# Folds of the modulation one group later, one weight split and one root moved, x asked for elsewhere, long score and mask products

## The edit

The fold of each modulation piece is put one group later. The split of the first gate unit is put before evacuation 17 in place of 15. ScalarE asks for x after it has copied the first modulation piece out, and takes the norms before the third piece in place of the fourth. The scores of a step are taken by one long product for each key head over the neighbouring blocks, a short one for the last block, and a long mask product whose middle part is zero; the second key head's scores of the windowed attention start on a bank of their own. After the input groups ScalarE evacuates the first gate group before the root of the norms, and takes the first exponentials before the third gate group.

```diff
@@ -84,9 +84,9 @@
 
 
 SPLIT_AT = {-(-5 * u // 2): u + 1 for u in range(U_GATE - 1)}
-SPLIT_AT[15] = U_GATE
+SPLIT_AT[17] = U_GATE
 MOD_AT = {3 + 4 * i: i for i in range(MOD2)}
-FOLD_AT = {5 + 4 * i: i for i in range(MOD2)}
+FOLD_AT = {6 + 4 * i: i for i in range(MOD2)}
 KA_AT = {25 + 2 * t: t for t in range(NT)}
 
 
@@ -231,7 +231,7 @@
         den = sb("den", [128, 2])
         rden = sb("rden", [128, 2, 2])
         identr = sb("identr", [128, 128], f32r)
-        maskr = sb("maskr", [128, 2, 128], f32r)
+        maskr = sb("maskr", [128, 384], f32r)
 
         with ExitStack() as first:
             def sa(name, shape, dt=f32, scope=first):
@@ -286,7 +286,7 @@
 
         psf = ps.rearrange("p b n -> p (b n)")
         turned_at = lambda v: 1536 + (512 * (v % 2) if pair(v // 2)[1] == 0 else 0)
-        s_pair = psf[:, 0:1792].rearrange("p (k c) -> p k c", k=2)
+        s_pairs = (psf[:, 0:2048].rearrange("p (k c) -> p k c", k=2), psf[:, 0:1792].rearrange("p (k c) -> p k c", k=2))
 
         ring_ready = [sem(f"ring_ready{s}") for s in range(RING)]
         half_ready = [[sem(f"half_ready{s}{h}") for h in range(2)] for s in range(RING)]
@@ -831,22 +831,32 @@
                         pe.wait_ge(side_free, l * NSIDE + SIDE["ka", NT - 1] + 2)
                     if j == NP // 2:
                         pe.wait_ge(side_free, l * NSIDE + SIDE["kc", NT - 1] + 2)
-                    for i, b in enumerate(blocks):
+                    s_pair, n = s_pairs[br], len(blocks)
+                    own = max(n - 1, 1)
+
+                    def part(kv, i, size, start):
+
+                        r, b = slice(64 * kv, 64 * kv + 64), blocks[i]
+                        return nc.tensor.matmul(s_pair[:, kv, 128 * i:128 * i + 128 * size],
+                                                qoT[r, 3 * br + g, 128 * t:128 * t + 128],
+                                                kT[r, br, 128 * b:128 * b + 128 * size], start=start, stop=True,
+                                                skip_group_check=True)
+
+                    last = part(0, 0, own, True)
+                    if own == 4:
+                        part(1, 0, 1, True).then_inc(bank_shared, 1)
+                        part(1, 1, 3, True)
+                        pe.wait_ge(bank_shared, l * NS * 3 + j - NP // 2 + 1)
+                    else:
+                        last = part(1, 0, own, True)
+                    if n > 1:
                         for kv in range(2):
-                            r = slice(64 * kv, 64 * kv + 64)
-                            if i == 4 and kv == 0:
-                                pe.wait_ge(bank_shared, l * NS * 3 + j - NP // 2 + 1)
-                            last = nc.tensor.matmul(s_pair[:, kv, 128 * i:128 * i + 128],
-                                                    qoT[r, 3 * br + g, 128 * t:128 * t + 128],
-                                                    kT[r, br, 128 * b:128 * b + 128], start=i <= kv, stop=True,
-                                                    skip_group_check=True)
-                        if i == 0 and len(blocks) == 5:
-                            last.then_inc(bank_shared, 1)
-                        if br == 0 and t < NS and b in (t - 1, t + 1):
-                            for kv in range(2):
-                                nc.tensor.matmul(s_pair[:, kv, 128 * i:128 * i + 128], identr[:, :],
-                                                 maskr[:, 0 if b < t else 1], start=False, stop=True,
-                                                 skip_group_check=True)
+                            last = part(kv, n - 1, 1, False)
+                    if br == 0 and t < NS:
+                        lo = 0 if t else 128
+                        for kv in range(2):
+                            last = nc.tensor.matmul(s_pair[:, kv, 0:128 * own], identr[:, :], maskr[:, lo:lo + 128 * own],
+                                                    start=False, stop=True, skip_group_check=True)
                     last.then_inc(s_done, 1)
 
                 def turn(v):
@@ -1111,11 +1121,6 @@
             act.wait_ge(cond_in, 32)
             nc.scalar.activation(condrow, condrow, ACT.Silu).then_inc(cond_silu, 1)
             act.wait_ge(cond_ready, 1)
-            arrived(act, 0, ("first", 1))
-            for t in range(NS):
-                act.dma_start(x[:, t], A["x_sample"][0, 128 * t:128 * t + 128]).then_inc(x_in[t], 16)
-            act.dma_start(x[:, NS], A["x_prompt"][0]).then_inc(x_in[NS], 16)
-            act.dma_start(rope[:, :, :, :], A["rope"]).then_inc(rope_in, 16)
             for l in range(DEPTH):
                 def square(i, t):
 
@@ -1167,10 +1172,16 @@
                     nc.scalar.activation(modraw[:, :], ps[:, 0, 0:4 * KB], ACT.Copy).then_inc(col1_ready, 1)
 
                 if l == 0:
-                    for c in range(MOD1):
-                        if c == MOD1 - 1:
-                            norms()
-                        first_part(0, c)
+                    first_part(0, 0)
+                    arrived(act, 0, ("first", 1))
+                    for t in range(NS):
+                        act.dma_start(x[:, t], A["x_sample"][0, 128 * t:128 * t + 128]).then_inc(x_in[t], 16)
+                    act.dma_start(x[:, NS], A["x_prompt"][0]).then_inc(x_in[NS], 16)
+                    act.dma_start(rope[:, :, :, :], A["rope"]).then_inc(rope_in, 16)
+                    first_part(0, 1)
+                    norms()
+                    first_part(0, 2)
+                    first_part(0, 3)
                     first_cols(0)
                 else:
                     split(0)
@@ -1242,12 +1253,12 @@
                 act.wait_ge(sq_used, l * 3 + 2)
                 act.wait_ge(side_done, l * NSIDE + SIDE["ka", NT - 1] + 1)
                 nc.scalar.activation(sqa, y[:, :, CQ:CQ + 512], ACT.Square).then_inc(sq_ready, 1)
-                root(NT + 1, rs100[:, :, 8:20], st100[:, :, 8:20])
 
                 def exps(j, kv):
 
                     t, br, g, blocks = pair(j)
                     n, b, v = 128 * len(blocks), j % 2, 2 * j + kv
+                    s_pair = s_pairs[br]
                     act.wait_ge(nm_ready, l * NP + j + 1)
                     if l or v >= 2:
                         act.wait_ge(pt_done, l * UNITS + v - 1)
@@ -1298,7 +1309,13 @@
                     elif kind == "kc":
                         qk_out(1, i)
 
-                for j in range(NP + 1):
+                extra("gate", 0)
+                root(NT + 1, rs100[:, :, 8:20], st100[:, :, 8:20])
+                extra("gate", 1)
+                for kv in range(2):
+                    exps(0, kv)
+                extra("gate", 2)
+                for j in range(1, NP + 1):
                     for kind, i in FILL[j][0]:
                         extra(kind, i)
                     if j < NP:
@@ -1411,7 +1428,9 @@
             nc.vector.tensor_reduce(fold[:, :], ident.rearrange("p (j s) -> p s j", j=4), axis=AX.X, op=ALU.add
                                     ).then_inc(fold_ready, 1)
             nc.vector.tensor_copy(identr[:, :], ident[:, :])
-            nc.vector.tensor_copy(maskr[:, :, :], mask[:, :, :]).then_inc(round_ready, 1)
+            nc.vector.tensor_copy(maskr[:, 0:128], mask[:, 0])
+            nc.vector.tensor_scalar(maskr[:, 128:256], ident[:, :], 0.0, None, ALU.mult)
+            nc.vector.tensor_copy(maskr[:, 256:384], mask[:, 1]).then_inc(round_ready, 1)
             steps = [0]
             TT, TS, STT = nc.vector.tensor_tensor, nc.vector.tensor_scalar, nc.vector.scalar_tensor_tensor
             for l in range(DEPTH):
@@ -1584,7 +1603,7 @@
                     n, b = 128 * len(blocks), j % 2
                     of = lambda a: a.rearrange("p (k g) -> p k g", k=2)[:, :, g]
                     dve.wait_ge(s_done, l * NP + j + 1)
-                    link(nc.vector.tensor_reduce(mx[:, b], s_pair[:, :, 0:n], axis=AX.X, op=ALU.max))
+                    link(nc.vector.tensor_reduce(mx[:, b], s_pairs[br][:, :, 0:n], axis=AX.X, op=ALU.max))
                     if br == 0:
                         link(STT(nm[:, b], mx[:, b], -SCALE, of(nsink), ALU.mult, ALU.min))
                         TT(eb[:, b], nm[:, b], of(sink), ALU.add).then_inc(nm_ready, 1)
```

## What the kernel has to compute

```python
def trunk_layer(x, cond, P, l, ctx):
    mod = (jax.nn.silu(cond) @ P['w_mod'][l] + P['b_mod'][l])[:, None, :]
    sh1, sc1, g1, sh2, sc2, g2 = jnp.split(mod, 6, axis=-1)
    h = rmsnorm(x, P['norm1_g'][l]) * (1 + sc1) + sh1
    aq, ak, av, bu, bv, cq, ck, cv, gl = jnp.split(h @ P['w_in'][l], SPLIT_IDX, axis=-1)
    ...                                   # norms of q and k per head, rotary embedding
    oa = windowed_attention(...)          # own block and its neighbours (band mask), plus 128 cached keys, with sinks
    oc = block_attention(...)             # all four blocks plus 128 cached keys
    ob = chunk_gmlp(bu, bv, ...)
    gates = jax.nn.sigmoid(gl)            # three gates of 1024 columns
    merged = gates[0] * (oa @ w_a_o) + gates[1] * (ob @ w_b_o) + gates[2] * (oc @ w_c_o)
    x = x + g1 * (merged @ P['w_out'][l])
    h2 = rmsnorm(x, P['norm2_g'][l]) * (1 + sc2) + sh2
    return x + g2 * expert_choice_moe(h2, ...)
```

## Baseline

| what | value |
|---|---|
| median of three runs | 2520.4 us |
| the profiled execution, its own time | 2517.75 us |
| its span in the trace | 2515.9 us |
| TensorE busy | 2295.7 us (91%) |
| VectorE busy | 1643.3 us (65%) |
| ScalarE busy | 1199.9 us (48%) |
| mean granted TensorE clock | 0.968 |
| stretch 60 to 195 us (input groups, layer 0) | TensorE 118.53 of 135.00 us, clock 0.96 |
| stretch 195 to 260 us (first attention steps, layer 0) | TensorE 55.52 of 65.00 us, clock 0.92 |
| stretch 1550 to 1750 us (later attention steps, layer 1) | TensorE 192.36 of 200.00 us, clock 0.99 |

### Profiler output for the unedited kernel

The page is one execution under the profiler, slowest core; times in us unless marked ns, Lnnn a source line. Parts: engine busy times, 40 slices in busy tenths (PEclk is TensorE's granted clock), DMA queues, the critical chain, the costliest instruction groups (busy, mean ns, idle before and its releaser), DMA issues.

```text
span 2515.9 us, 37569 instructions
## 1 busy us (share of the span) xinstructions
PE 2295.7 (91%) x14601; PEld 1766.6 (70%) x14601; DVE 1643.3 (65%) x1933; ACT 1199.9 (48%) x1340; POOL 257.7 (10%) x240
## 2 busy tenths in 40 slices
PE   6988899999789999999959899999994999999997
PEld 4767779899656666666647787898993666666664
DVE  3245545534778888898833564554356888988886
ACT  4223323312267777767642332332223677777774
POOL 1102000001111101111001110000011101111011
PEclk9998999999889999999979999999996999999998
DMA  8451111105599999999945410111244999999996
GB/s 296 168 212 35 53 60 35 60 34 185 213 361 360 380 374 374 373 374 380 364 159 175 164 37 18 60 35 59 84 185 167 338 370 373 374 374 380 374 376 212
DMA packets 271390, 566.10 MB, mean 225 GB/s; under 512 B 10568, under 2 KB 12680, under 8 KB 271216
## 3 DMA queue, kind: packets, MB, share of 16 engines
q1 hardware_dynamic: 254848, 509.64, 56.2%
q0 software_dynamic: 14512, 48.05, 6.4%
q10 hardware_dynamic: 1904, 6.62, 0.7%
HBM read 542.71 MB, written 24.18 MB: 225 GB/s over the span
## 4 chain that ended last, share of the span: by engine, by line
PE 64%; issue 3%; DVE 2%; DMA 2%; ACT 1%; POOL 0%; DVEq 0%; ACTq 0%; SPq 0%; POOLq 0%
PE ps L1047 40%; PE ps L754 13%; PE ps L905 3%; PE ps L1037 1%; PE ps L839 1%; PE ps L881 1%; DMA ring<-in_w_down 1%; PE ps L701 1%; PE ps L864 1%; PE ps L715 1%; DVE w_lo L1770 1%; DMA ring<-in_w_up 1%; PE ps L975 0%; DMA xg<-x_norm,idx 0%; PE ps L746 0%
## 5 line engine op out<-in xcount | busy, mean ns | idle before, releaser
L1770 DVE TENSOR_TENSOR w_lo<-ring,w_hi 128x2048 fp32r<-128x2048 f32 x384 | 877.9, 2287 | 128.6 <-ACT w_hi L1355 127.6
L1355 ACT ACTIVATE w_hi<-ring 128x2048 fp32r<-128x2048 f32 x384 | 736.5, 1919 | 307.6 <-PE ps L1047 254.5
L1047 PE MATMUL ps<-w_hi,xT 128*80 128x512 f32 x2112 | 667.9, 395 | 2.2 <-DVE xT L1776 2.2
L754 PE MATMUL ps<-WH,HTH 128*128 128x256 f32 x1840 | 541.6, 294 | 14.7 <-ACT Y L1284 9.1
L754 PE MATMUL ps<-ringL,HTH 128*128 128x256 f32 x1840 | 520.7, 283 | 0.0
L754 PE MATMUL ps<-WH,HTL 128*128 128x256 f32 x1840 | 520.1, 283 | 0.0
L1047 PEld LDWEIGHTS ps<-w_hi,xT 128*80 128x80 f32 x2112 | 314.8, 149 | 178.5 <-issue 4.3
L1047 PE MATMUL ps<-w_lo,xT 128*80 128x512 f32 x1056 | 417.9, 396 | 0.0
L754 PEld LDWEIGHTS ps<-WH,HTH 128*128 128x128 f32 x1840 | 352.3, 191 | 42.4 <-issue 23.3
L754 PEld LDWEIGHTS ps<-ringL,HTH 128*128 128x128 f32 x1840 | 352.6, 192 | 0.8
L754 PEld LDWEIGHTS ps<-WH,HTL 128*128 128x128 f32 x1840 | 351.5, 191 | 0.0
(11 more groups left out here) (194 smaller groups left out, 2096.6 us busy)
## 6 DMA issues: line engine op xcount, KB each, us to landing
ring<-in_w_gate SPq DMA_DIRECT2D x128, 1024.0 KB, 11.4
ring<-in_w_up SPq DMA_DIRECT2D x128, 1024.0 KB, 10.9
ring<-in_w_down SPq DMA_DIRECT2D x128, 1024.0 KB, 11.7
ring<-in_w_mod SPq DMA_DIRECT2D x23, 2048.0 KB, 7.9
ring<-in_w_in SPq DMA_DIRECT2D x18, 2048.0 KB, 7.8
ring<-in_w_out SPq DMA_DIRECT2D x4, 2048.0 KB, 9.3
ring<-in_w_o SPq DMA_DIRECT2D x4, 1536.0 KB, 6.3
Y<-x_save POOLq DMA_DIRECT2D x10, 512.0 KB, 7.1
```

The lines of the kernel that those rows point to most:

```text
L754: last = nc.tensor.matmul(dst, a[:, t, k], w, start=k == 0 and i == 0, stop=k == KB - 1 and i == 2)
L1047: last = nc.tensor.matmul(ps[0:CE, bank], lhs[:, a, kb], w[:, u, k], start=kb == 0 and i == 0, stop=kb == KB - 1 and i == 2)
L1355: nc.scalar.activation(w_hi[:, u % UB], ring[:, raw[0], 4 * (u % 2):4 * (u % 2) + 4], ACT.Copy).then_inc(hi_ready, 1)
L1770: TT(w_lo[:, u % UB], ring[:, raw[0], 4 * (u % 2):4 * (u % 2) + 4], w_hi[:, u % UB].bitcast(f32), ALU.subtract).then_inc(lo_ready, 1)
```

## Forecast, written ahead of the run

TensorE was taken to bound both touched stretches. Folds 18, split 8, root 12, scores 6 and loads of x nothing sum to 44 us, taken as 42: 2478 us, between 2462 and 2500.

## On the chip

New time over old: 0.9778, so faster.

The changed kernel takes 2465.01 us (median of four runs, 2464.06 to 2466.59) where the kernel before takes 2521.38 us on the same chip (2512.4 to 2522.95): a ratio of 0.9778, 95% interval 0.9756 to 0.98, or 56 us less. It was run once more beside the last experiment and took 2465.42 us, a ratio of 0.9794 (0.9772 to 0.9816). The profiled execution took 2466.59 us, with a span of 2464.8 us against 2515.9.

A forecast was written before the change was run, and what follows sets the result against it.

The forecast's parts named there:

- The folds: Modulation folds, both layers: eight TensorE waits of 1.2 us each for ScalarE's copy go, about 9 us a layer, 18 us.
- The split: First layer's first gate unit: 8.4 us standstill behind late weights goes; 8 us, plus 2 for clock, less 2 for VectorE.
- The root: Second gate group's 4.1 us wait for ScalarE goes, with about 2 us of slower clock behind it, twice: 12 us.
- The scores: Attention: long products save little; masks save about 0.4 us in each of 12 steps with two neighbours; counted 6 us.
- The strongest way to the other side: Attention: 864 records each a third longer, 23 us more, while waits only move; then 2540 us; slower given 0.03.
- The loads of x: ScalarE's earlier request for x: saves nothing, since the last piece of weights lands late anyway.
- The 2 us that the forecast took off its sum: Whole kernel: the terms' sum of 44 us was taken as 42 us, giving 2478 us.

The follow-up runs named there:

- the last experiment: The changed kernel with the scores of the unmasked attention alone taken by ten products of 128 columns, windowed steps keeping long products: 2458.01 us (0.9761).

## Afterwards

### Why the prediction was right, and where its sizes were off

The forecast was 2478 us (2462 to 2500), and the kernel takes 2465. The main cause of the measured 56 us is that TensorE no longer waits for ScalarE, and for one late load, in the input groups and the first attention steps, and no longer runs at the lower clock behind the longer of those waits. Put back one by one, these three orders lengthen their own stretches of the trace by 38.5 us, of the 51 by which the profiled executions of the two kernels differ. Shorter scores and masks of the windowed attention come on top. These are four savings, none of which carries the rest: putting one step back alone in the changed kernel costs 20.5 us for the folds, 12.9 for the split of the first gate unit, 13.2 for the root and the first exponentials, and 10.9 for the score and mask products, 57.5 together, each known to a few microseconds.

- The folds, forecast at 18 us: right in mechanism. The eight waits of 1.2 us a layer vanish from the list of waits and come back when the fold alone is put back (9.3 us in layer 0). Net they are 8.0 us in layer 1 and 7 to 8 in layer 0, since the first scores now wait 1.2 us more, by the times for VectorE.
- The split, forecast at 8 us, in the first layer alone: right. With it put back a stall of 8.9 us returns in layer 0, the first scores start 7.1 us later, and layer 1 needs the same 142.5 us up to its scores. The time of the runs (12.9 us) is larger than this stretch.
- The root, forecast at 12 us, "4.1 us" of wait and "about 2 us of slower clock behind it, twice": right in mechanism, and too small in the traces. With the root and the first exponentials put back, the stretch from the first scores to the first weighted sum is 8.5 and 7.0 us longer. 4.5 us of either are waits (the second step's wait for its exponentials, 1.6 us, comes back too and was left out of the term), and 4.0 and 2.5 us are nearly the same products at a mean clock of 0.82 and 0.87 in place of 1.00. The time of the runs, 13.2 us, lies between.
- The scores, forecast at 6 us by masks, with long products that "save little": the size was near (4.5 us by the lengths of the steps, 10.9 by the time with them put back), but partly by luck, since two terms behind it were wrong and work against each other. Scores and masks of the 12 steps with two neighbours save 0.71 us each, where 0.4 was counted, and the 12 with one neighbour 0.25 us, where nothing was: 11.5 us. Of the 0.71 us only 0.29 are the masks; 0.42 are the scores, which masks no longer interrupt. Against that the 24 steps of five blocks lose 0.3 us each: with short products in these steps alone the kernel took 2458.01 us, 7.4 us less. The strongest way to the other side was that long products end the overlap of the two key heads, 23 us. The rows do not bear it out: four blocks, three of them by long products, take 1.07 us where the pace of the short ones gives 1.05. The loss stands at the last block, whose weight load waits 0.67 us for an earlier score product; by the rows this break can make up all of it, but no run took it out alone.
- The loads of x, forecast at nothing: the last piece's small products start at 39.39 us in place of 39.61. TensorE's wait for ScalarE, which takes the norms a piece earlier, moved to the third piece (7.2 us in place of 2.9 at the fourth). The first product of the input weights starts at 50.78 us in place of 51.01, and at 49.9 us in a second profiled execution, so by these starts it is worth about 1 us at most; no run put this step back alone. For the 10 us after 41 us the profile gives a clock of 0.50 in place of 1.00, but the products took the same time (busy 5.97 us of 10 in both), so no loss is read from it.

By stretches the terms come to 16, 7, 15.5 and 4.5 us, 43 us, close to the sum of 44 (38.5 without the scores). The two profiled executions differ by 51 us and the runs by 56. What the sum lacked lies in the traces where nothing was forecast beside the products: the remaining attention steps, 10.4 us shorter in the two layers where the lengths of scores and masks explain under 4. With the score and mask products put back alone these steps were 9.0 us longer again. The kernel before ran three windows of 14 to 15 us there, at 293, 1520 and 1726 us, at a mean clock of 0.88 or 0.89, about 1.7 us of lost work each; the changed kernel's profiled execution ran all its 538 us of such steps at 1.00. That the change removes these stretches is not shown: a second profiled execution of the changed kernel had two of them in layer 1, at 1445 and 1674 us, and took no longer. That the time with one step put back exceeds the stretch that the step touches (20.5 against 16 us, 12.9 against 7.1) is in part such stretches (in either execution the remaining steps of layer 1 took 4.3 us longer, with the same instructions) and otherwise open. The 2 us that the forecast took off its sum were off the wrong way.

### What to carry to other kernels

Where an engine works in a fixed order, read its list of waits by who released it, and move the producer or the consumer by one place: a wait of 1.2 us that comes 16 times was worth more than the one long stall of 8.4 us. Price a wait of TensorE with the clock behind it, from the granted clock of that stretch: around the gate groups a third to a half of the cost of the waits was the products after them (4.0 of 8.5 and 2.5 of 7.0 us), while the folds' waits of 1.2 us cost no clock (it was 1.00 from 1319 to 1437 us in the kernel before, with eight of them). Merge products where a merge removes work (a mask of three blocks in one product), but look at each shape: the same merge lost 0.31 us a step where the next product had to wait for a bank that earlier products were still filling.

### What the runs showed of the hardware that was not expected

- Twenty short score records of 64 rows, from the two key heads in turn, follow each other at 0.066 us (1.31 us for 20). Long records of the two heads keep this pace: four blocks, three of them by long records, took 1.07 us, where 16 short records at 0.066 us would take 1.05 (an estimate). The Trainium skill, "TensorE: Matmul & The Clock Gate", Part 3 (The mechanism), says that products on different groups of rows overlap while matmuls start and end in program order. The trace agrees on the overlap (1.07 us). The order of the ends fits the wait of the step of five blocks: the product waited for is a short one, but a long product of the other head stands ahead of it, and the load that waits starts only 1.20 us after the step's first products. That this is the reason is not shown.
- A switch of ScalarE's function table cost 1.28 us and no more, also where it was put between two gate groups for the root: the load starts at 188.46 us, as soon as the engine is free, and the root at 189.75. The Trainium skill, "ScalarE: Activation LUTs", What ACT_TABLE_LOAD costs, adds a drain of 1.38 us to each switch; this trace shows none, and the measurement decides.
- Short stretches at the lower clock came also without a stall of several microseconds ahead. In the kernel before, the one at 1526 us (a mean clock of 0.88 from 1520 to 1534 us) follows two idle times of TensorE of 1.08 and 0.51 us within 3 us. In the changed kernel such stretches came in one profiled execution and not in the other.
